# A two-layer decoder trunk on eight cores: products of the gated MLP moved to GpSimd, another bank order for the first down groups, another chunk order in the first pair

**Trace summary.** The page is one execution under the profiler, slowest core; times in us unless marked ns, Lnnn a source line. Parts: engine busy times, 40 slices in busy tenths (PEclk is TensorE's granted clock), DMA queues, the critical chain, the costliest instruction groups (busy, mean ns, idle before and its releaser), DMA issues.

```text
span 2145.7 us, 31830 instructions; the slowest of 8 cores (2134.8 to 2145.7 us)
## 1 busy us (share of the span) xinstructions
PE 1904.5 (89%) x12288; PEld 945.7 (44%) x12288; DVE 1258.6 (59%) x1720; ACT 826.1 (39%) x995; POOL 125.1 (6%) x240
## 2 busy tenths in 40 slices
PE   1878878999999999999998887899999999999997
PEld 1644534444544444443455554444444434434444
DVE  2643554334678658658773544633456874874876
ACT  3366555222344124224436555622233430430443
POOL 1000000000000000000010000000001000000000
PEclk9999999999999999999999999999999999999998
DMA  9100100222122222222130010021203222213213
GB/s 221 18 14 2 31 11 11 34 41 45 28 40 33 39 35 31 38 40 27 19 57 11 6 26 11 11 35 30 45 15 55 35 33 36 38 27 45 32 18 157
DMA packets 38658, 79.56 MB, mean 37 GB/s; under 512 B 4320, under 2 KB 8544, under 8 KB 38496
## 3 DMA queue, kind: packets, MB, share of 16 engines
q0 software_dynamic: 33760, 60.39, 19.4%
q1 hardware_dynamic: 4752, 17.15, 2.4%
HBM read 129.51 MB, written 8.39 MB: 64 GB/s over the span
## 4 chain that ended last, share of the span: by engine, by line
PE 53%; DVE 23%; issue 12%; ACT 9%; DMA 2%; DVEq 0%; SPq 0%; ACTq 0%; POOL 0%; POOLq 0%
PE ps L465 18%; PE ps L651 13%; DVE tg L1059 10%; DVE tv L1059 6%; ACT tv L795 5%; PE ps L638 5%; PE ps L512 4%; PE ps L532 3%; PE ps L607 3%; PE ps L614 3%; ACT Pt L736 3%; PE ps L472 2%; DMA xs<-xt 2%; DVE hs L838 1%; PE ps L458 1%
## 5 line engine op out<-in xcount | busy, mean ns | idle before, releaser
L465 PE MATMUL ps<-hs,ring 128*128 128x512 bf16 x4608 | 1074.1, 384 | 70.3 <-DVE tv L1059 44.7
L465 PEld LDWEIGHTS ps<-hs,ring 128*128 128x128 bf16 x4608 | 446.0, 99 | 616.5 <-issue 119.3
L651 PE MATMUL ps<-hid,ring 128*128 128x512 bf16 x1408 | 308.8, 380 | 16.7 <-DVE hid L1038 15.1
L736 ACT ACTIVATE Pt<-ps 128x1024 bf16<-128x1024 f32 x320 | 277.6, 895 | 80.9 <-PE ps L512 47.5
L1059 DVE SCALAR_TENSOR_TENSOR tv<-ps,pv,tv 128x1024 f32<-128x1024 f32 (+2 forms) x176 | 225.8, 1283 | 119.0 <-ACT tv L795 109.8
L1059 DVE SCALAR_TENSOR_TENSOR tg<-ps,pv,tg 128x1024 f32<-128x1024 f32 (+2 forms) x176 | 225.0, 1279 | 32.5 <-ACT tg L795 23.4
L651 PEld LDWEIGHTS ps<-hid,ring 128*128 128x128 bf16 x1408 | 136.9, 98 | 183.4 <-issue 23.0
L801 ACT ACTIVATE tg<-tg 128x1024 f32<-128x1024 f32 x88 | 93.1, 1058 | 316.2 <-DVE tg L1059 316.1
L795 ACT ACTIVATE tg<-ps,pv 128x1024 f32<-128x1024 f32 x88 | 106.1, 1205 | 274.4 <-PE ps L465 270.7
L512 PE MATMUL ps<-qz,kz 72*128 72x512 bf16 (+3 forms) x640 | 184.1, 358 | 0.0
L532 PE MATMUL ps<-Vt,Pt 128*128 128x65 bf16 x2176 | 121.4, 196 | 55.9 <-ACT Pt L736 55.7
(11 more groups left out here) (82 smaller groups left out, 1303.3 us busy)
## 6 DMA issues: line engine op xcount, KB each, us to landing
ring<-w_up POOLq DMA_DIRECT2D x88, 256.0 KB, 3.8
ring<-w_in POOLq DMA_DIRECT2D x64, 256.0 KB, 4.4
xs<-xt SPq DMA_DIRECT2D x16, 512.0 KB, 28.1
yt<-yst SPq DMA_DIRECT2D x16, 512.0 KB, 2.7
ring<-w_down POOLq DMA_DIRECT2D x32, 224.0 KB, 3.7
ring<-w_ab POOLq DMA_DIRECT2D x16, 256.0 KB, 4.5
ring<-w_out POOLq DMA_DIRECT2D x16, 256.0 KB, 5.2
ring<-w_down POOLq DMA_DIRECT2D x16, 256.0 KB, 3.8
```

Of the source, the lines that this page charges most:

```text
L465: ins = t.matmul(bank(b), w[:, kc, :], hs[:, c, kc, :], start=(kc == 0), stop=(kc == 7))
L651: ins = t.matmul(bank(b), w[:, kc, :], hid[:, kc, chunk(c)], start=(kc == 0), stop=(kc == hi - lo - 1))
L736: a.activation(Pt[:, pi, 0:w], ps[:, sl * 1024:sl * 1024 + w], AF.Exp, scale=0.125).then_inc(act.sem, act.mark("E", l, s))
```

**Old kernel.**

| what | value |
|---|---|
| median of 3 runs | 2145.11 us (2144.34 to 2147.32) |
| the profiled execution, its own time | 2146.74 us |
| its span, slowest core (core 3) | 2145.7 us |
| spans of the eight cores | 2134.8 to 2145.7 us |
| mean granted TensorE clock | 0.981 to 0.985 |
| TensorE busy | 1904.5 us, 89% |
| VectorE busy | 1258.6 us, 59% |
| ScalarE busy | 826.1 us, 39% |
| GpSimd busy | 125.1 us, 6% |

**Reference program.**

```python
def conv_gated_mlp(h, w_up, conv_w, conv_b, w_down):
    a = h @ w_up                                  # (B,S,2F), F = 2816, S = 2048
    ap = jnp.pad(a, ((0, 0), (CONV_WIDTH - 1, 0), (0, 0)))
    c = conv_b + sum(conv_w[j] * ap[:, j:j + S] for j in range(CONV_WIDTH))   # 3 taps
    gate, val = jnp.split(c, 2, axis=-1)
    return (jax.nn.silu(gate) * val) @ w_down
...
h = rms_norm(x, norm_ffn_g[layer])
x = x + conv_gated_mlp(h, w_up[layer], conv_w[layer], conv_b[layer], w_down[layer])
```

**Change tried.**

1. 82 of the 88 products are issued by GpSimd instead of VectorE: in each pass all but the last pair's second half. They stand in GpSimd's program between its weight loads: first half's product, the pair's two loads, second half's product. The order of the loads among themselves and the tiles they wait for are those of before. VectorE keeps the six last products of the passes, right behind their taps.
2. `DOWN_BANKS` is (0, 4, 1, 2, 3, 5, 6, 7) instead of (0, 4, 5, 1, 2, 3, 6, 7).
3. In the second half of pair 0 of a layer TensorE projects gate chunk 2, value chunk 2, gate chunk 3, value chunk 3, instead of gate 2, gate 3, value 2, value 3.
4. Down groups of chunks 2 and 3 also wait for GpSimd's last product.

```diff
 def pool_program():
+    loaded = [0]
+    def refill(n):
+        for i in range(loaded[0], min(loaded[0] + n, len(tiles))):
+            if i >= RING:
+                pool.wait_ge("tile used", tiles[i - RING])
+            src, nk = tile_source(tiles[i])
+            s = i % RING
+            g.dma_start(out=ring[s][:, 0:nk, :], in_=src).then_inc(ring_in[s], lands(ring_in[s], "tile", tiles[i]))
+        loaded[0] = min(loaded[0] + n, len(tiles))
+    def product(l, i, hf):
+        p = (i >= 8) + (i >= 15)
+        pool.wait_ge("silu", l, i, hf)
+        pool.wait_ge("tap", l, i, 1, hf)
+        g.tensor_tensor(hid[:, i - FPASS[p][0], hf * 1024:(hf + 1) * 1024], tg[:, hf, :], tv[:, hf, :],
+                        ALU.mult).then_inc(pool.sem, pool.mark("hid", l, i, hf))
     g.dma_start(out=cb[:, :], in_=cb_d).then_inc(cb_in, lands(cb_in, "cb"))
-    for i, key in enumerate(tiles):
...
+    refill(RING)
+    g.dma_start(out=wpl[:, :, :, :], in_=w_pool_d).then_inc(wpl_in, lands(wpl_in, "wpl"))
+    for l in range(L):
+        if l > 0:
+            pool.wait_ge("acc", MIX[l], 3, 7)
+        g.dma_start(out=kz[64:72, :, :, :], in_=oh_d).then_inc(oh_in, lands(oh_in, "oh", l))
+        refill(16)
+        refill(24)
+        refill(8)
+        for p, (lo, hi) in enumerate(FPASS):
+            for i in range(lo, hi):
+                product(l, i, 0)
+                refill(2)
+                if i < hi - 1:
+                    product(l, i, 1)
+            refill(8)
 def down(l, p, m, c, b, by, *name):
+    if c >= 2:
+        pe.wait_ge("hid", l, hi - 2, 1)
     pe.wait_ge("hid", l, hi - 1, c // 2)
 def ffn(l):   # TensorE
-    for part in range(2):
-        col = i + 22 * part
+    turns = [(0, 0), (0, 1), (1, 0), (1, 1)]
+    if (i, hf) == (0, 1):
+        turns = [(0, 0), (1, 0), (0, 1), (1, 1)]
+    for part, k in turns:
+        col, c = i + 22 * part, 2 * hf + k
         w = weights(l, "up", col)
-        for c in (2 * hf, 2 * hf + 1):
-            claim(4 * part + c, "tap", l, i, part, 1 if c else 0)
-            ins = project(w, n, c, 4 * part + c)
+        claim(4 * part + c, "tap", l, i, part, 1 if c else 0)
+        ins = project(w, n, c, 4 * part + c)
+        if k == 0:
+            continue
         ins.then_inc(pe.sem, pe.mark("up", l, i, part, hf))
 def ffn(l):   # VectorE
-                if part == 0 and pend:
-                    product(*pend.pop())
-            pend.append((i, hf))
-    product(*pend.pop())
+    product(p, hi - 1, 1)
-DOWN_BANKS = (0, 4, 5, 1, 2, 3, 6, 7)
+DOWN_BANKS = (0, 4, 1, 2, 3, 5, 6, 7)
```

More of the change, by code:

```diff
@@ L390, in pool_program @@
             g = pool.e
-            g.dma_start(out=cb[:, :], in_=cb_d).then_inc(cb_in, lands(cb_in, "cb"))
-            onehots = {RING - 1: 0, index[(1, "q", 0)] + RING - 1: 1}
-            for i, key in enumerate(tiles):
[L394 to L405, removed]
+            loaded = [0]
@@ L1032, in ffn, with product @@
                 after = MIX[l + 1] if l + 1 < L else LAST
-                pend = []
-                def product(i, hf):
+                def product(p, i, hf):
                     dve.wait_ge("silu", l, i, hf)
                     dve.wait_ge("tap", l, i, 1, hf)
-                    v.tensor_tensor(hid[:, i - FPASS[[i < 8, i < 15, True].index(True)][0], hf * 1024:(hf + 1) * 1024],
-                                    tg[:, hf, :], tv[:, hf, :], ALU.mult).then_inc(dve.sem, dve.mark("hid", l, i, hf))
+                    v.tensor_tensor(hid[:, i - FPASS[p][0], hf * 1024:(hf + 1) * 1024], tg[:, hf, :], tv[:, hf, :],
+                                    ALU.mult).then_inc(dve.sem, dve.mark("hid", l, i, hf))
                 for p, (lo, hi) in enumerate(FPASS):
```

**Effect.** New time over old: 0.9938, so faster.

The changed kernel takes 2134.16 us (median of 4 runs) against 2145.12 us. Those of the changed kernel took 2132.45 to 2134.90: ratio 0.9938, 95% interval 0.9918 to 0.9958, so some 13 us or 0.6% faster (9 to 18 us by the interval). 2132.6 was forecast, with 2127 to 2141 as range. The profiled execution took 2133.43 us, 13.3 less than that of before.

What follows compares the result with a forecast made beforehand. VectorE and ScalarE in turn were taken to set the pace, not VectorE's sum of work. Pass ends 8.7 plus first pairs 3.8 made 12.5 us, so 2145.1 less 12.5 gave 2132.6 us; range 2127 to 2141.

Steps and rivals of the forecast that it cites:

- Steady state worth nothing: Steady half of a pair: products leaving VectorE gain 0, hidden by SiLU and the third tap; period stays 7.60 us.
- D: Length of one GpSimd product, taken as 2.43 us, two passes of VectorE's 1.216.
- The slack of 6.0: Steady state: GpSimd's product may last up to 6.0 us before the period grows.
- No contention: Gate taps stay 1.28 us beside GpSimd's product; the rival that it disturbs them, up to 2331 us, had chance 0.10.
- The down starts: Pass ends: TensorE starts down groups earlier, with the bank order 1.46, 1.7 and 1.18 us a layer, 8.7 in both.
- I take it that the clock stays up: First pair, TensorE's shortened wait for chunk 3: full clock behind it, together 3.8 us gained; otherwise 0 to 0.6.
- the 0.6 us of layer 1: First pair of layer 1: next gate taps came 8.21 us later, not 7.60, with TensorE behind; 0.6 more gain.
- 1.78: First pair: gate chunk 3 is out 1.78 us after TensorE restarts behind its wait for chunk 3.
- the 0.15 that the prediction adds to a start at the down groups: Pass ends: each start of TensorE at the down groups adds 0.15 us to 1.73 us a group.
- the sum, 12.5: Whole gain forecast: 8.7 us at the pass ends plus 3.8 us in the first pairs of both layers.
- The rival that the clock falls anyway: First pairs: TensorE's clock falls despite the shorter wait, gain 8.7 + 0 to 0.6, time 2136.1 us; chance 0.14.

Runs made afterwards that it cites:

- The first two experiments: GpSimd's products alone (changed kernel with old bank and chunk orders): 0.9978; the two new orders alone (kernel before, products on VectorE): 0.9992.
- the second experiment: Kernel before with the new bank order and the new chunk order, products still on VectorE: 0.9992, 1.7 us less.

**Why the prediction was right, and where not.**

*Steady state worth nothing.* Right. The half is 7.60 before, after, and with the product twice as long; it falls to 6.9 only when ScalarE's order is changed, with the product on either engine. The products were hidden by SiLU and the third tap of value.

*D.* The size was nearly right: 2.43 assumed, 2.357 measured; the Trainium skill's figure (GPSIMD Engine Reference, section Performance versus the Vector engine) gave an estimate of 2.25, 5% short. The slack of 6.0 was bracketed by 4.86 and 7.36.

*No contention.* Right: 1279 ns a gate tap with and without a product beside it. It agrees with the Trainium skill, SBUF — State Buffer, section Who interferes with whom, by which VectorE instructions with at most one SBUF input stay out of the lock.

*The down starts.* The mechanism was right in each pass: 1.2 us earlier, kept in passes 0 and 1 only because the new bank order takes the third group off the last value taps. The first two experiments show that the parts need each other: 4.7 and 1.7 us alone, 13 together. What failed here is a size: 2.9 and 3.4 forecast, 4.2 and 4.4 measured. The missing term, put at nothing, is TensorE's clock. Behind the 2.51 us wait of the kernel before it fell in 8 of 16 starts of pass 0 (1.25 us each) and 12 of 16 of pass 1 (some 0.6 each), on the mean of the cores 1.25 + 0.9 us in both layers together; behind the new 1.29 it never fell.

*"I take it that the clock stays up."* This step failed. Behind the 2.16 us that were left it fell in 6 of 16 first pairs, among them both of the slowest core, and the gain was 2.1, not 3.8. It rested on one start, at core 3, behind which the clock happened to stay up; the same row on core 5 would have said the opposite. The falls are 1.0 of the missing 1.7. Another 0.3 is the 0.6 us of layer 1, which only 4 of the 16 first pairs had before. The last 0.4 is a size: the third tap of gate starts 1.99 us behind TensorE's restart at full clock (599.48 to 601.47 on core 0), where 1.78 was counted without the 0.15 that the prediction adds to a start at the down groups.

So TensorE's clock was misjudged twice with opposite signs, -1.0 us in the first pairs and +2.2 at the down groups, and with the 0.7 of the other two misses that is why the sum, 12.5, stands so near to 13.2: that nearness is luck. The rival that the clock falls anyway came true in 6 of 16 first pairs, and the place where the clock counted most, the down groups, was in neither the sum nor a rival. That filling the wait mends it is shown by 0 fallen clocks in 24 first pairs, against 31 of 80 in the five profiled programs that left the 2.16 us empty. Why the clock falls behind the same 2.51 us in one pass and not in another was not settled: the second experiment shows only that it moves with the program's timing. Nor was a step of 0.35 to 0.37 us that lengthens two single halves of layer 0 and none of layer 1, on every core: before, one at the end of pass 1 and one in pass 2; after, one in pass 0, where it takes 0.37 from the gain, and one in pass 2.

**What to carry to other kernels.**

Read the steady loop as a chain with its start times before moving work off an engine: an engine that is idle right behind the work in question gains nothing from losing it, and here one exchange of two instructions in ScalarE's queue was worth more than four times as much as the whole change with its 82 products (57 us in the kernel before, against 13). A product on the slower engine still paid where it was the next thing somebody waited for: by itself in pass 2, and in passes 0 and 1 only together with the bank order that removed the wait behind it. Before resting a term on how TensorE's clock behaves behind a wait, look at that wait on every core and every repetition, and take the share in which it fell.

**What the runs showed of the hardware that was not expected.**

TensorE's clock fell from 2.4 to 1.2 GHz behind waits as short as 1.96 us, and not always behind 3.8. Counted over the profiled executions: behind 1.29 us never in the 48 starts of the changed kernel; behind 1.96 in 9 of 48; behind 2.16 in 5 to 8 of 16, in each of five programs; behind 2.51 in 0 to 14 of 16, depending on the pass and the program; behind 3.8 in 42 of 48; behind 3.88 in 16 of 16. A fall cost 1.1 to 1.7 us, 0.6 where it ran into another stop, and up to 2.9 behind the 3.8 us of the doubled product. With 2.2 us of TensorE's idle time filled by ten matmuls of no use, it fell in 0 of 24 first pairs.

GpSimd's product of two float32 operands of 1024 columns takes 2.36 us where VectorE's takes 1.22, and VectorE's taps, which read one operand from PSUM, keep their 1279 ns beside it.
